# A hybrid decoder layer on eight cores: projections, the convolution's norm and the tile loop in another order

## The edit

The mixer pass is put in another order. The second and third pass stay as they are. Lines below are those of the changed kernel.

1. TensorE projects v, then f and q, then mq, then cb and ca, then hgate. In p1 to s the previous group's sums (`ln_sums`) stand behind v instead of at the end of the tile stage. VectorE's stage becomes: carry copy, first half of the norm (`ln_center`, L1264), decays of heads 0 and 1, second half (`ln_scale`, L1275), decay 2, gates 0 and 1, decay 3, gates 2 and 3, windows. ScalarE follows, with its window copies (`key_windows`, L929) between and behind the gates. GpSimd loads the weights in the new order in p0.
2. The norm has pages of its own (`LF`, `LK`), and the finished branch lies in them instead of over the windows. The waits of the windows and of the sample's keys for the branch's store are gone; GpSimd's squares wait for it instead.
3. ScalarE takes only the values of the convolution out of PSUM in p0 to p3. GpSimd makes the squares (`squares`, L1636) in the second and fourth tile, and adds the first two pages, so three square pages are summed by matmul instead of four.
4. The copy of the unscaled q into its window goes from VectorE to ScalarE.
5. In a tile the scores of a unit are asked for one unit ahead (TensorE, VectorE's `maxes`), ScalarE's norm squares move to the end of the tile before, the squares of o ahead of the second exponential, VectorE's norm scaling ahead of the state, and five taps instead of eight stand ahead of the state's step.

```diff
-        cTp = rb(132 * KB, 4, 512)
+        cTp = rb(79.5 * KB, 4, 512)
+        def LF(G, n):
+            return rf(71.5 * KB + 2048 * n, 512) if G.kind == "p" else Fp(G, n)
+        def LK(G, n):
+            return rf(79.5 * KB + 2048 * n, 512) if G.kind == "p" else Kp(G, n)
...
@@ TensorE, stage_proj @@
+                else:
+                    ln_sums(GROUPS[G.gi - 1])
+                for h in range(4):
+                    mm(bank(b)[:, 0:Wg], feat("f", h)).then_inc(*proj_done.up(G.name, "f", h))
...
@@ TensorE, ln_sums @@
-                mm(bank(5)[:, 0:G.W], [(ones32[:], Kp(G, j)) for j in range(4)]).then_inc(*sums_done.up(G.name))
+                if G.kind == "p":
+                    pe.wait_ge(*csq_ready.at(G.name))
+                mm(bank(5)[:, 0:G.W], [(ones32[:], LK(G, j)) for j in range(3 if G.kind == "p" else 4)]).then_inc(*sums_done.up(G.name))
...
@@ TensorE, stage_tiles @@
+                att_score(0)
                 for tt in range(4):
-                    att_score(2 * tt)
...
-                    conv_part(G, tt // 2, (0, 1), 16 * (tt % 2), 16 * (tt % 2) + 8)
-                    att_T(2 * tt)
-                    att_score(2 * tt + 1)
+                    conv_part(G, tt // 2, (0, 1), tap, tap + 5)
...
-                    conv_part(G, tt // 2, (0, 1), 16 * (tt % 2) + 8, min(16 * (tt % 2) + 16, 31))
+                    att_T(2 * tt)
+                    att_score(2 * tt + 1)
+                    conv_part(G, tt // 2, (0, 1), tap + 5, min(tap + 16, 31))
                     att_av(2 * tt)
...
                     att_T(2 * tt + 1)
+                    if tt < 3:
+                        att_score(2 * tt + 2)
                     og_T(G, tt)
...
-                ln_sums(G)
...
@@ ScalarE, stage_proj @@
+                        act.copy(qtall[:, :, 0, :], qdall[:, :, 0, :])
...
@@ ScalarE, conv_out_ @@
-                act.activation(out=Kp(G, j), in_=bank(b)[:, 0:G.W], func=AF.Square, scale=0.5, bias=vecT[:, j, 31:32]).then_inc(*conv_evac.up(G.name, j))
+                if G.kind == "p":
+                    act.activation(out=LF(G, j), in_=bank(b), func=AF.Identity, scale=0.5, bias=vecT[:, j, 31:32]).then_inc(*conv_evac.up(G.name, j))
...
@@ VectorE, stage_proj @@
+                    ln_center(Pv)
+                decay(0)
+                decay(1)
+                if Pv:
+                    ln_scale(Pv)
+                decay(2)
+                gated(0)
+                gated(1)
+                decay(3)
+                gated(2)
+                gated(3)
...
-                        dve.wait_ge(*br_out[0].at(G.gi - 1))
-                    dve.tensor_copy(qtall[:, :, 0, :], qdall[:, :, 0, :])
...
-                    dve.wait_ge(*br_out[0].at(3))
...
@@ GpSimd @@
+            def squares(G, J):
+                if J == 0 and G.gi:
+                    pool.wait_ge(*br_out[0].at(G.gi - 1))
+                for c in range(2):
+                    pool.wait_ge(*conv_evac.at(G.name, 2 * J + c))
+                    ins = pool.tensor_tensor(LK(G, J + c), LF(G, 2 * J + c), LF(G, 2 * J + c), op=ALU.mult)
...
+                    pool.tensor_tensor(LK(G, 0), LK(G, 0), LK(G, 1), op=ALU.add).then_inc(*pool_step.up(G.name, "sq", 2))
...
                         o_root(G, tt)
+                        if tt % 2:
+                            squares(G, tt // 2)
```

261 lines of the change are left out of this document (145 added, 116 removed).

## The program it belongs to

```python
z = einsum('bld,de->ble', rmsnorm(x), w_in)
ca, cb, hq, hf, hi, hgate, mq, gl = split(z)
u = ca * sigmoid(cb)                          # branch A: gate, depthwise conv of 31 taps,
c = silu(layernorm(dwconv(u)))                #   LayerNorm over 512 channels, swish
logf = log(lb + (1 - lb) * sigmoid(hf))       # branch B: recurrence with decays, in chunks of 32
k = (1 - lb) * sigmoid(-hf);  q = silu(hq);  v = hi
o = rmsnorm(hgrn2_chunkwise(q, k, v, logf)) * silu(hgate)
om = softmax(mq @ mem_k.T * scale) @ mem_v    # branch C: attention to 256 memory rows
merged = g0 * (c @ w_conv) + g1 * (o @ w_hg) + g2 * (om @ w_mem)
x = x + rmsnorm(merged @ w_out)
x = x + rmsnorm((silu(h @ w_gate) * (h @ w_up)) @ w_down)
```

## Where the time went without the edit

| | |
|---|---|
| median of 3 runs | 1606.68 us (1602.54 to 1698.52) |
| profiled execution | 1621.19 us, span of its slowest core (core 7) 1619.5 us |
| spans of the cores | 1585.0 to 1619.5 us |
| mean granted TensorE clock of the cores | 0.89 to 0.909 |
| busy time of core 7 | TensorE 1329.3 us, VectorE 679.1, ScalarE 513.9, GpSimd 196.1 |

### Profiler output for the unedited kernel

How to read it: one execution, slowest core, us unless ns; L and a number is a source line. 1 busy time by engine, 2 the same in 40 slices (tenths; PEclk the granted TensorE clock), 3 DMA queues, 4 the chain that set the end, 5 groups by cost and what they waited for, 6 DMA issues and landing times.

```text
span 1619.5 us, 23437 instructions; the slowest of 8 cores (1585.0 to 1619.5 us)
## 1 busy us (share of the span) xinstructions
PE 1329.3 (82%) x8268; PEld 666.4 (41%) x8268; DVE 679.1 (42%) x1020; ACT 513.9 (32%) x1095; POOL 196.1 (12%) x325
## 2 busy tenths in 40 slices
PE   0977867876894764539998989768999999999997
PEld 0434424433442443314444444443444444444445
DVE  5475485476566435214454555432122122121122
ACT  2436446445444436202232323322101111111111
POOL 2332032031113103000010100110000000000000
PEclk9997987897897875569999999878999999999887
DMA  7967815914903996960355421339411020030020
GB/s 156 196 117 108 166 27 90 171 39 77 153 35 62 120 232 237 314 235 1 85 147 144 132 95 53 111 101 328 157 65 40 1 104 26 1 118 13 1 85 27
DMA packets 47517, 176.96 MB, mean 109 GB/s; under 512 B 12251, under 2 KB 13275, under 8 KB 37405
## 3 DMA queue, kind: packets, MB, share of 16 engines
q1 hardware_dynamic: 37037, 128.80, 23.5%
q0 software_dynamic: 10368, 46.67, 20.8%
HBM read 182.86 MB, written 77.20 MB: 161 GB/s over the span
## 4 chain that ended last, share of the span: by engine, by line
PE 67%; DVE 11%; DMA 7%; issue 6%; ACT 5%; POOL 2%; SPq 0%; DVEq 0%; ACTq 0%; POOLq 0%
PE Q L448 51%; PE Q L833 11%; DVE arena L1289 2%; PE Q L570 2%; DMA arena<-gains 2%; DMA br_d<-arena 1%; DMA o_mv<-arena 1%; DVE stat L1335 1%; DVE arena L1326 1%; ACT arena L1002 1%; DMA arena<-b_kt 1%; POOL stat L1577 1%; ACT arena L984 1%; DMA arena<-b_late 1%; DVE arena L1283 1%
## 5 line engine op out<-in xcount | busy, mean ns | idle before, releaser
L448 PE MATMUL Q<-arena 128*128 128x512 bf16 (+3 forms) x5096 | 956.2, 350 | 102.3 <-DVE arena L1453 41.4
L448 PEld LDWEIGHTS Q<-arena 128*128 128x128 bf16 x5096 | 469.3, 103 | 579.5 <-issue 161.6
L1492 DVE TENSOR_TENSOR arena<-arena,Q 128x512 bf16<-128x512 f32 (+1 forms) x110 | 66.8, 608 | 286.2 <-PE Q L448 285.4
L833 PE MATMUL Q<-arena 128*128 128x512 bf16 x748 | 172.6, 396 | 0.0
L1169 ACT ACTIVATE arena<-Q 128x512 f32<-128x512 f32 (+1 forms) x110 | 58.6, 533 | 300.7 <-PE Q L448 298.6
L1503 POOL TENSOR_SCALAR stat<-stat 128x1 f32<-128x1 f32 x70 | 18.5, 264 | 1007.9 <-ACT arena L860 1007.9
L1136 ACT ACTIVATE arena<-Q 128x512 f32<-128x512 f32 (+1 forms) x120 | 63.6, 533 | 211.5 <-PE Q L448 167.5
L1453 DVE SCALAR_TENSOR_TENSOR arena<-arena,Q 128x512 f32<-128x512 f32 (+1 forms) x120 | 70.9, 605 | 124.1 <-PE Q L448 82.4
L833 PEld LDWEIGHTS Q<-arena 128*128 128x128 bf16 x748 | 75.5, 101 | 95.8 <-issue 33.5
L860 ACT ACTIVATE arena<-Q 128x1024 bf16<-128x1024 f32 x34 | 34.8, 1023 | 177.2 <-PE Q L833 127.9
L570 PE MATMUL Q<-arena 64*64 64x512 bf16 x992 | 79.4, 468 | 2.1 <-issue 1.9
(11 more groups left out here) (162 smaller groups left out, 1093.4 us busy)
## 6 DMA issues: line engine op xcount, KB each, us to landing
b_late<-w_late POOLq DMA_DIRECT2D x27, 1024.0 KB, 13.8
arena<-x_all SPq DMA_DIRECT2D x34, 512.0 KB, 4.4
arena<-b_late SPq DMA_DIRECT2D x10, 1024.0 KB, 20.3
arena<-b_late SPq DMA_DIRECT2D x8, 1152.0 KB, 13.5
x_d<-arena SPq DMA_DIRECT2D x17, 512.0 KB, 4.4
arena<-x_d SPq DMA_DIRECT2D x17, 512.0 KB, 3.3
y<-arena SPq DMA_DIRECT2D x17, 512.0 KB, 2.6
arena<-b_late SPq DMA_DIRECT2D x13, 512.0 KB, 19.1
```

The source lines that it names most:

```text
L448: ins = pe.matmul(out, lhsT=a, rhs=b, start=(start and i == 0), stop=(stop and i == n - 1))
L833: ins = pe.matmul(bank(b), lhsT=act3(j)[:, 128 * tt:128 * tt + 128], rhs=wfd[:, j, 512 * hf:512 * hf + 512], start=(j == 0), stop=(j == 21))
L1492: dve.tensor_tensor(act3(j)[:, 0:G.W], sg3(j % 2)[:, 0:G.W], bank(2 * (j % 2) + 1)[:, 0:G.W], op=ALU.mult).then_inc(*act_ready.up(G.name, j))
```

## Forecast, written ahead of the run

Before 717.05 us a wait-bound mixer, its tiles paced by a loop through all engines; after it TensorE. Projections 27, p0 2, tiles 13 and sample 3 sum to 45 us off 1606.68: 1561.7, said as 1561, range 1528 to 1594.

## On the chip

The edit saved 2.7% of the run time.

The changed kernel took 1561.93 us (median of 4 runs, 1553.91 to 1565.99). Its ratio to the kernel before is 0.9728 (95% interval 0.9657 to 0.9799): faster by 2.7%, some 44 us. Later, on another chip, it gave 0.9723 (0.97 to 0.9747). The forecast was 1561 us, and the profiled execution took 1565.99 us.

What follows compares the result with a forecast made beforehand.

Steps and rivals of the forecast that it cites:

- steps 1 to 3: Projection of p1 to p3: v 6.93 us, sums 8.12, norm 10.6 with two decays between its halves; done at 38.2.
- step 4: Projection of p1 to p3: two decays and four gates take 14.5 us; gates don't wait for TensorE if no bank is late.
- step 6: End of the projection: six window products take 7.5 us, plus 3.5 a group for lying beside GpSimd's gate products.
- The full price by the rule that the prediction cites: Windows beside GpSimd: second to issue stands until the first is done; 4.92 us a group, sum 4 us lower.
- the 5.49: VectorE's copy before the key windows in p2 lasted 5.49 us; taken as agreeing with contention from GpSimd's four gate multiplications.
- p0: First group: memory values' store about 2 us earlier as ScalarE empties banks as they fill; gain 2 us (0 to 4).
- Tiles: Tile loops: new order and early v save 2.4 us each in p0 to p2, 6 in p3; sum 13 (-14 to 32).
- The 1.3 us a group: Tiles: cost of GpSimd's five added products holding two-input VectorE instructions, taken from a span of 0 to 8 us.
- the first rival: GpSimd holds VectorE fully: projections 4 us worse, squares in tiles 27; gain 14, time 1593; chance 0.19.
- The second rival: Little contention, better clock: projections gain 38, squares cost nothing, faster taps; gain 78, time 1529; chance 0.16.
- Sample: Sample group: without the store wait VectorE is late next, 34 us instead of 41.7; 3 counted (-2 to 9).
- The slower rival: A busier mixer leaves less clock afterwards: 21.6% on 852.68 us of TensorE time, 184 us, time 1746; chance 0.05.

Runs made afterwards that it cites:

- conv_ahead: Changed kernel with GpSimd's conversions of every second tile issued ahead of its squares; no total time given, p1 3.7 us and p2 0.5 shorter than the control.
- omt_own: Changed kernel with a group's attention output in pages of its own; no total time given, p1 and p2 63.4 and 63.2 us.
- gates_first: Changed kernel with gates again ahead of decays and queries and p0's weights in old order; no total time given, 28 us more over p1 to p3's projections.
- keys_early: Changed kernel with only the sample's first state ahead of p3's branch store on SyncE and the first keys right behind its landing: 1552.83 us.
- best1: Changed kernel with omt_own, keys_early, conv_ahead and GpSimd's gate products held until the last window product: 1533.87 us, ratio 0.9561 to the kernel before.

## Afterwards

### Why the prediction was right, and where it was not

- **v, sums, norm (steps 1 to 3)**: right to 0.2 us, with two errors that cancel. v took 9.41 us instead of 6.93, the sums 6.17 instead of 8.12: what comes first out of the tiles gets less clock (granted 0.74 over v, a mean of the two levels of 1.2 and 2.4 GHz, and 1.00, the upper one, over the sums; before, when the sums came first, 0.76 over them).
- **"The gates don't wait" (step 4) failed.** It held "if no bank is late"; a bank was late, as the memory queries had become early enough to meet the previous store. The waits there are 5.84 us in p2 on core 6, at most 1.1 in any group where the store is early (conv_ahead) and at most 1.4 where the copies don't wait for it (omt_own). GpSimd's squares had been priced by what they hold up on VectorE, and not by the DMA issues behind them.
- **Windows beside GpSimd (step 6)**: right mechanism, size 4.4 instead of 3.5 a group. The full price by the rule that the prediction cites, 4.92, was nearer. But the 5.49 was no evidence for that rule, as the prediction has it: that copy has one on-chip input, and it started 0.41 us ahead of GpSimd's first product (358.00 against 358.41). Together with the gates p1 to p3 gained 26.3 instead of 32.7.
- **p0**: the store of the memory values was said to come 2 us earlier. It lands 5.2 us earlier (108.7 against 113.9) and the first maximum comes 5.4 earlier; the last store also lands sooner after its issue (10.7 us instead of 12.7), probably as copies that follow the banks spread the four stores; gates_first gives 3 us of p0's 9 to the order, and the rest was not taken apart. The tiles behind it gain 3.7.
- **Tiles**: the order was 10.8 and measured 13.6, the excess being mostly the taps. The 1.3 us a group that squares on GpSimd were to cost don't show. That ends the larger part of the first rival; its smaller part, the full price for the windows, was nearly right. The second rival had the squares right.
- **Sample: wrong sign.** "What is late next is VectorE" failed. Late next were ScalarE, whose copies meet the store of step 4 here too, and SyncE with its state loads. The moved loads are part of the change, and I had weighed only the wait that was removed. keys_early gets 6.5 of the 9 us back, best1 all.
- **The slower rival**: the long part kept its length (926.1 against 930.5), so a busier mixer cost no clock behind it.

The forecast hit because p0 and the tiles gave 16 us more than counted, and the projections and the sample 21 less, with 4 from a slow stretch of the clock on two cores in the profile before, which the change did not cause.

### What to carry to other kernels

When instructions are added to an engine that also issues DMAs, follow each DMA behind them to its landing and to whoever reuses its page: here two squares of 1.04 us, with what they wait for, put two transfers behind the stores and made one store land 6 to 7.5 us later. When work is moved forward, look at what it overwrites; a wait that the old order covered becomes real. And a transfer queue is an order like any engine's: what must land first stands first, and loads that are needed late stand last.

### What the runs showed of the hardware

- Where VectorE's products of two on-chip operands meet GpSimd's, both stretch: 7.6 to 11.9 us and 4.94 to 9.49. The Trainium skill, "SBUF — State Buffer", section "Who interferes with whom", has the second to issue stand until the first is done; the ends of the single products, each behind one of the other engine, agree with that, instruction by instruction. The kernel before does not: its one VectorE copy, 0.29 us long in p0, where it lies alone, was issued 0.41 us ahead of GpSimd's first product and lasted 5.49 us, through all four of them, while they took their usual 4.92.
- SyncE was held 22.62 and 12.66 us in the issue of a single load of states, while the DMA share was 0.99. The four loads just ahead took 2.44 us together, and the same last four 2.34 before the change, when they were issued after the branch store had landed.
